# Gate projections in other banks, an output projection that begins with high parts, and single waits reordered

**Profiler page.** One profiled execution on the slowest core, in us unless ns is written; L12 is line 12 of the kernel. 1 busy time (PEld: TensorE's weight loads), 2 busy tenths in 40 slices (PEclk: granted clock), 3 DMA queues, 4 the chain that ended last, 5 costly groups with the idle time before them and its releaser, 6 DMA issues.

```text
span 775.4 us, 11681 instructions
## 1 busy us (share of the span) xinstructions
PE 754.1 (97%) x3876; PEld 613.2 (79%) x3876; DVE 484.0 (62%) x888; ACT 408.5 (53%) x816; POOL 454.8 (59%) x262
## 2 busy tenths in 40 slices
PE   6999999999999999998999999999999999999998
PEld 6787888888888788887887888777777777777676
DVE  4777868585858768595951022366666666666756
ACT  7565663738274564838531243355555555555641
POOL 6466685748494876747845335754554546555261
PEclk9999999999999999999999999999999999999999
DMA  8267565654625455543632323323223122231002
GB/s 262 59 205 169 179 141 168 158 165 108 205 69 142 156 137 175 149 164 89 212 109 89 109 82 104 109 80 87 66 86 105 55 84 62 92 105 40 15 1 109
DMA packets 100197, 91.11 MB, mean 118 GB/s; under 512 B 5456, under 2 KB 87728, under 8 KB 97080
## 3 DMA queue, kind: packets, MB, share of 16 engines
q1 hardware_dynamic: 95760, 66.99, 29.5%
q10 hardware_dynamic: 4264, 23.50, 10.0%
q0 software_dynamic: 128, 0.05, 0.0%
HBM read 88.13 MB, written 2.39 MB: 117 GB/s over the span
## 4 chain that ended last, share of the span: by engine, by line
PE 75%; DVE 12%; ACT 5%; issue 5%; POOL 3%; DVEq 0%; ACTq 0%; POOLq 0%
PE bank L1569 61%; DVE c_acc L1115 5%; PE bank L1722 2%; PE bank L1696 2%; PE bank L1829 2%; PE bank L1708 1%; POOL w_lo L511 1%; PE bank L1859 1%; POOL stat L502 1%; PE bank L1670 1%; ACT c_acc L720 1%; PE bank L1683 1%; ACT w_hi L673 1%; DVE tmp L1166 1%; DVE BT L1130 1%
## 5 line engine op out<-in xcount | busy, mean ns | idle before, releaser
L511 POOL TENSOR_TENSOR w_lo<-w_raw,w_hi 128x1024 fp32r<-128x1024 f32 x104 | 258.8, 2491 | 219.1 <-ACT w_hi L673 218.8
L1569 PE MATMUL bank<-hn_hi,w_hi 128*128 128x512 f32 x376 | 150.8, 401 | 3.1 <-DVE BT L1130 3.1
L1569 PE MATMUL bank<-hn_hi,w_lo 128*128 128x512 f32 x376 | 146.9, 391 | 0.0
L1569 PE MATMUL bank<-hn_lo,w_hi 128*128 128x512 f32 x376 | 146.5, 390 | 0.0
L673 ACT CAST w_hi<-w_raw 128x1024 fp32r<-128x1024 f32 x104 | 108.3, 1044 | 71.6 <-PE bank L1569 66.0
L1569 PE MATMUL bank<-w_hi,hn_hi 128*128 128x512 f32 x320 | 128.4, 401 | 3.4 <-DVE hn_lo L1230 2.5
L1569 PE MATMUL bank<-w_hi,hn_lo 128*128 128x512 f32 x320 | 125.1, 391 | 0.0
L1569 PE MATMUL bank<-w_lo,hn_hi 128*128 128x512 f32 x320 | 124.6, 389 | 0.0
L1115 DVE SCALAR_TENSOR_TENSOR c_acc<-bank,par,c_acc 128x510 f32<-128x510 f32 (+1 forms) x128 | 95.9, 749 | 26.8 <-ACT c_acc L720 17.7
L1569 PEld LDWEIGHTS bank<-hn_hi,w_hi 128*128 128x128 f32 x376 | 70.7, 188 | 19.6 <-issue 4.5
L1569 PEld LDWEIGHTS bank<-hn_hi,w_lo 128*128 128x128 f32 x376 | 70.6, 188 | 15.2
(11 more groups left out here) (246 smaller groups left out, 1246.3 us busy)
## 6 DMA issues: line engine op xcount, KB each, us to landing
w_raw<-in_ssd_w_in SPq DMA_DIRECT2D x48, 512.0 KB, 4.4
w_raw<-in_attn_w_in SPq DMA_DIRECT2D x64, 256.0 KB, 3.1
rows<-acs_rows ACTq DMA_DIRECT2D x14, 1024.0 KB, 6.3
edec<-exp_rows ACTq DMA_DIRECT2D x16, 512.0 KB, 6.4
w_raw<-in_ssd_w_out SPq DMA_DIRECT2D x16, 512.0 KB, 3.7
w_raw<-in_attn_w_out SPq DMA_DIRECT2D x16, 256.0 KB, 3.1
wbias<-bias_rows SPq DMA_DIRECT2D x8, 448.0 KB, 4.0
rows<-in_x SPq DMA_DIRECT2D x4, 512.0 KB, 5.2
```

What stands on the lines that cost most here:

```text
L511: nc.gpsimd.tensor_tensor(w_lo[:, s, :], w_raw[:, s, :], f32(w_hi[:, s, :]), ALU.subtract)\
L1569: ins = T.matmul(dst, a[i], b[j], start=first and n == 0, stop=last and n == 2)
```

**Old kernel.**

| | before |
|---|---|
| median of three runs | 778.48 us (777.66 to 779.48) |
| the profiled execution's own time | 777.15 us |
| its span, first to last instruction | 775.4 us |
| mean granted TensorE clock | 0.999 |
| TensorE busy | 754.1 us (97%), 3876 products |
| TensorE weight load busy | 613.2 us (79%) |
| VectorE busy | 484.0 us (62%) |
| ScalarE busy | 408.5 us (53%) |
| GpSimd busy | 454.8 us (59%) |
| DMA | 91.11 MB, mean 118 GB/s |

**Task.**

```python
def ssd_mixer(h, ...):
    proj = h @ w_in
    z, xbc, dt = jnp.split(proj, [SSD_D_INNER, SSD_D_INNER + SSD_CONV_DIM], axis=-1)
    xbc = jax.nn.silu(conv(xbc) + conv_b)                  # depthwise, 5 taps
    xs, bm, cm = jnp.split(xbc, ...)
    dt = jax.nn.softplus(dt + dt_bias)
    y = direction(0, False) + direction(1, True) + xs * d_skip
    y = rmsnorm(y * jax.nn.silu(z), norm_w)
    return y @ w_out

def direction(...):                                        # in chunks of 128
    y_diag = einsum('bclgn,bcsgn,bgrcls,bcsgrp->bclgrp', C, B, L, X)   # G = C B^T, weighted by L
    states = einsum('bcsgn,bgrcs,bcsgrp->bcgrpn', B, decay_states, X)
    prev = scan over the chunks
    y_off = einsum('bclgn,bcgrpn,bgrcl->bclgrp', C, prev, exp(a_cs))
    return y_diag + y_off

def diff_attn_mixer(h, ...):
    q, k, v, z = split(h @ w_in)                           # q, k are RMS-normalised per head
    o = (softmax(q0 k0 + bias) - lam * softmax(q1 k1 + bias)) @ v
    return (rmsnorm(o, subln) * (1 - lam_init) * jax.nn.silu(z)) @ w_out
```

**Change tried.** The gate projections of slots 0 and 1 go to bank 5 (that of G) and bank 4 (until now that of the B transposes), and the B transposes to bank 1; the last group keeps its B transposes in bank 4 and its slot 1 in bank 1. The waits of the projections, of G and of the states follow. The first output unit does the high rows' products with both parts of the weights for all four row blocks, then the low rows'. In the last iteration the high and low parts of the first gated tiles come earlier and in another order, and GpSimd's split waits for the first two low parts. The first attention head's last unit works row block by row block, and ScalarE copies each when it is done. The stores of the decay rows go from ScalarE's queue to SP's. The softplus' exponential is written to a bank. GpSimd does the last squares ahead of a split, and one split near the end waits for `qk_ready`.

```diff
@@ banks
+        u_part = bank[5][:, 0:NC * 2 * HEADS]
...
-            return bank[ssd_unit(m, half, slot).c % 2]
+            if slot == 1 and not (isinstance(m, int) and m * 2 + half == GROUPS - 1):
+                return bank[4]
+            return bank[5] if slot == 0 else bank[ssd_unit(m, half, slot).c % 2]
+        def bt_bank(g):
+            return bank[4 if isinstance(g, int) and g == GROUPS - 1 else 1]
@@ SP
             ssd_loads(0, 0, range(3))
+            sp.wait_ge(rows_sb, 1)
+            sp.dma_start(acs_rows, tmp[0:2 * HEADS, :]).then_inc(rows_out, 16)
+            sp.wait_ge(erows_sb, 1)
+            for d in range(2):
+                sp.dma_start(exp_rows.rearrange("i (q d) l -> d q i l", d=2)[d],
+                             sq[d * HEADS:(d + 1) * HEADS, 0, :]).then_inc(erows_out, 16)
             load_rows(sp, 0)
@@ GpSimd
+                        if slot == 0 and last_g:
+                            pool.wait_ge(gs_done, 2)
                         split_lo(ssd_unit(m, half, slot).plus(AHEAD))
...
             for n in range(UNITS_O1):
+                if n == 6:
+                    squares(GROUPS - 1)
                 split_lo(fixed(U_O1 + n + AHEAD))
                 if n == 1:
                     bias_table()
                 if n == 6:
-                    squares(GROUPS - 1)
                     pool.wait_ge(ssq_sb, 1)
...
+            pool.wait_ge(qk_ready, AH)
             split_lo(fixed(U_O2 + 3))
@@ ScalarE
-            nc.scalar.activation(flat(dtb), flat(dtb), ACT.Exp, scale=-1.0).then_inc(sp_a, 1)
+            nc.scalar.activation(u_part, flat(dtb), ACT.Exp, scale=-1.0).then_inc(sp_a, 1)
...
-                for r in ((0,) if first else () if last_g else (2,),
-                          (1, 2, 3) if first else (2, 3) if last_g else (3,), (), (), (), ())[slot]:
+                for r in ((0,) if first else (2,), (1, 2, 3) if first else (3,), (), (), (), ())[slot]:
                     exps(g, r)
...
                     if slot == 1 and last_g:
+                        gated_hi(0)
                         evacuate(m, half, slot)
-                        gated_hi(0)
                         gated_hi(1)
                         copy_b(GROUPS - 1)
                         split_hi(ssd_unit(m, half, slot).plus(AHEAD))
+                        gated_hi(2)
+                        gated_hi(3)
...
+                            if isinstance(it, int) and it == 0 and c < NC - 1:
+                                act.wait_ge(row_mm, c + 1)
+                            elif isinstance(it, int) and it == 0:
+                                act.wait_ge(unit_done, U_AT + UPH)
                             nc.scalar.activation(qkvz[:, c, :], bank[c][:, :], ACT.Copy,
@@ VectorE
-            V.tensor_scalar(flat(xdw), flat(dtb), 1.0, None, ALU.add).then_inc(sp_v, 1)
+            V.tensor_scalar(flat(xdw), u_part, 1.0, None, ALU.add).then_inc(sp_v, 1)
...
-                    if slot >= 2 and last_g:
+                    if slot > 2 and last_g:
                         gated_lo(2 * slot - 2)
                         gated_lo(2 * slot - 1)
...
-                    if scan and slot < 2 and not first and not (slot == 1 and last_g):
+                    if scan and slot < 2 and not first:
                         pair_sums(m * 2 + half, ((0, 1), (2,))[slot])
+                    if slot == 1 and last_g:
+                        gated_lo(0)
                     if slot in slots and slot < 2:
                         silu(m, half, slot)
                     if slot == 1 and last_g:
-                        gated_lo(0)
-                        gated_lo(1)
-                        pair_sums(GROUPS - 1, (2,))
+                        for t in range(1, 4):
+                            gated_lo(t)
@@ TensorE
                 pe.wait_ge(lo_done, u.u + 1)
-                if isinstance(m, int) and u.u < SLOTS:
+                if slot == 0:
+                    after(pe, off_used, (m * 2 + half) * 4)
+                    if isinstance(m, int) and m == 0 and half == 0:
+                        pe.wait_ge(erows_sb, 1)
+                elif isinstance(m, int) and u.u < SLOTS:
                     after(pe, silu_done, u.u - 3)
-                else:
+                elif slot > 1 or isinstance(m, int) and m * 2 + half == GROUPS - 1:
                     pe.wait_ge(silu_done, u.u - 1)
...
-                    pe.wait_ge(silu_done, g * SLOTS + 4)
+                    pe.wait_ge(silu_done, g * SLOTS + 5)
                     for c in range(NC):
-                        ins = T.transpose(bank[4][:, c * P:(c + 1) * P], BT[:, c * P:(c + 1) * P], ident[:, :])
+                        ins = T.transpose(bt_bank(g)[:, c * P:(c + 1) * P], BT[:, c * P:(c + 1) * P], ident[:, :])
...
                 if slot == 2:
+                    if not last_g:
+                        pe.wait_ge(silu_done, g * SLOTS + 6)
                     pe.wait_ge(xdec_done, g * 2 + 2)
...
+            def out_first(u):
+                w = tuple(t[:, u.slot, 0:512] for t in (w_hi, w_lo))
+                pe.wait_ge(gs_hi, 1)
+                for c in range(NC):
+                    for j in range(2):
+                        T.matmul(bank[c][:, :], gated(0, c)[0], w[j], start=j == 0, stop=False)
+                pe.wait_ge(gs_done, 1)
+                for c in range(NC):
+                    T.matmul(bank[c][:, :], gated(0, c)[1], w[0], start=False, stop=False)
+                pe.wait_ge(gs_done, 2)
+                w = tuple(t[:, u.slot, 512:1024] for t in (w_hi, w_lo))
+                for c in range(NC):
+                    ins = product(bank[c][:, :], gated(1, c), w, False, False)
+                ins.then_inc(unit_done, 1)
...
+            def first_rows(u):
+                pe.wait_ge(lo_done, u.u + 1)
+                for c in range(NC):
+                    for kk in range(2):
+                        w = tuple(t[:, u.slot, kk * 512:kk * 512 + 512] for t in (w_hi, w_lo))
+                        ins = product(bank[c][:, :], col(hn, KT - 2 + kk, c), w, False, kk == 1)
+                    ins.then_inc(row_mm if c < NC - 1 else unit_done, 1)
```

More of the change, by code:

```diff
@@ L257, in build @@
             sem("ot_hi"), sem("ot_lo"))
+        row_mm = sem("row_mm")
         out_mm, res_done, out_done = sem("out_mm"), sem("res_done"), sem("out_done")
@@ L769, in copy_b @@
                 after(act, st_done, g * 3)
-                nc.scalar.copy(B_nat[:, :, :].rearrange("p c w -> p (c w)"), bank[4][:, :])\
+                nc.scalar.copy(B_nat[:, :, :].rearrange("p c w -> p (c w)"), bt_bank(g)[:, :])\
                     .then_inc(x_nat_in, 1)
@@ L844, in _ @@
             nc.scalar.activation(sq[0:2 * HEADS, 0, :], bank[5][0:2 * HEADS, :], ACT.Exp).then_inc(erows_sb, 1)
[L845 to L850, removed]
             tanh(-1, 1, 3)
@@ L871, in _ @@
                     squares(GROUPS - 1)
-                for t in range(2 * n + 2, min(2 * n + 4, GT)):
+                for t in range(2 * n + 2 if n else GT, min(2 * n + 4, GT)):
                     gated_hi(t)
@@ L952, in stage_ops @@
                     if has(0):
-                        act.wait_ge(unit_done, it * UPH + (U_AT + UPH))
+                        if not (isinstance(it, int) and it == 0):
+                            act.wait_ge(unit_done, it * UPH + (U_AT + UPH))
                         after(act, tqk_done, it * 2)
@@ L1092, in _ @@
             dve.wait_ge(sp_a, 2)
-            V.tensor_scalar(flat(xdw), flat(dtb), 1.0, None, ALU.add).then_inc(sp_v, 1)
+            V.tensor_scalar(flat(xdw), u_part, 1.0, None, ALU.add).then_inc(sp_v, 1)
             dve.wait_ge(sp_v, 2)
-            own(V.scalar_tensor_tensor(flat(etot), flat(xdw), 1.0, flat(dtb), ALU.subtract, ALU.subtract))
+            own(V.scalar_tensor_tensor(flat(etot), flat(xdw), 1.0, u_part, ALU.subtract, ALU.subtract))
             own(V.reciprocal(flat(dtb), flat(xdw)))
@@ L1749, in out_unit @@
                     pe.wait_ge(ssq_sb, 1)
-                out_half(u, 4 * hf, kp, kp == UNITS_O1 // 2 - 1, ready=gs_done if hf == 0 else None)
+                if n == 0:
+                    out_first(u)
+                else:
+                    out_half(u, 4 * hf, kp, kp == UNITS_O1 // 2 - 1, ready=gs_done if hf == 0 else None)
             def next_t(k):
@@ L1917, in head_iteration @@
                         pe.wait_ge(hT_lo, KT)
-                    head_unit_part(head_unit(m, half, s // 2), (m * 2 + 1 + half) * NC, s // 2, s % 2)
+                    if it == 0 and s > 5:
+                        if s == 6:
+                            first_rows(head_unit(m, half, 3))
+                    else:
+                        head_unit_part(head_unit(m, half, s // 2), (m * 2 + 1 + half) * NC, s // 2, s % 2)
                     if it == 0 and s == 1:
```

**Estimate beforehand.** TensorE was taken to bound the kernel, busy 754.1 of 775.4 us. Terms 3.1 + 2.2 + 1.4 + 0.3 + 1.0 gave 8.0 us at best, cut to 6.5 for returning VectorE waits: 772.0 us, between 769.0 and 776.2.

**After the run.** Change in run time: -1.2%.

The changed kernel took 769.13 us (median of four runs, 768.96 to 769.22) against 778.38 us before (four runs, 777.66 to 779.48), so it is 9.25 us faster by the medians. The measured ratio is 0.9879 with a 95% interval of 0.9864 to 0.9894 (the two medians alone give 0.9881). The profiled executions tell a little less: the span fell from 775.4 to 767.5 us, by 7.9. The clock accounts for part of the difference: before's later executions had a mean granted TensorE clock between 0.995 and 1.000 and spans from 775.4 to 778.3 us (775.4 to 775.8 where it was 1.000), while all four of the changed kernel had 1.000 and 767.2 to 767.5, so that at equal clock the change is worth about 8.2 us, an estimate from these spans.

The account below looks back on a forecast made before the run.

Parts of the forecast that it names:

- The gate projections in other banks: Group loop: six waits of the first gate projection for the B stream's silu vanish with its new bank; all 3.1 us counted.
- what a wait costs beyond the idle time shown for it: TensorE: each wait costs some 0.16 us more than its row says; 1.6 us on ten waits, 1.0 counted.
- The faster start-up I count as none: Start of the kernel: the faster start-up was counted as no gain.
- The wait at the end for the attention weights (am): Near the end: the delayed GpSimd split may return 0.3 us of the 1.6 us on am.
- The output projection's waits for the low parts of the gated tiles (hn_lo): Output products: high parts come first, later low parts are made earlier; 2.2 of 2.5 us counted.
- The waits for the first head's projections (qkvz, 0.87 us) and for the last squares (sq_acc, 0.82): First head finished row by row, squares ahead of a split: most of 0.9 and the 0.8 us, 1.4 together.
- the sum of 8.0: Whole kernel: 3.1 + 2.2 + 1.4 + 0.3 + 1.0 = 8.0 us gained at best.
- what would return on VectorE: VectorE, whose order changes too: some gains return as waits, so 6.5 us was taken instead of 8.0.
- The way by which I feared the opposite: States in seven groups wait some 0.9 us each, delayed split holds the end 2 us: 780 us; slower had chance 0.04.

**Why the prediction was right in direction and too small.**

The forecast was 772.0 us, 6.5 below before; the kernel took 769.13, 9.25 below. That is at the very edge of the range given (769.0 to 776.2): the median lies 0.13 us inside it, while 0.9879 of 778.38 us is 768.96, just outside. The direction and the main mechanism held: TensorE is busy nearly all the time, no product was added or removed, and the time fell with its waits. Of the 7.9 us by which the span fell, 4.7 are idle time of TensorE and 3.2 busy time, though the products are the same, since part of what a wait costs is recorded as busy: a product behind a wait takes 0.47 us against the usual 0.39. The main cause of the outcome is that waits of TensorE ended earlier or vanished; the largest part is the six waits for the B stream's silu, 3.1 us in the list before and none after. With the banks alone put back they returned (3.8 us) and the span grew by 3.2 us (the median time by 4.3).

The sum failed in its terms, in both directions, so it is partly luck that it came this near. By the starts of the same products in both traces:

- The gate projections in other banks were priced at 3.1 us and most of 1.0 for what a wait costs beyond the idle time shown for it. The loop of groups gained 2.2 us net. The waits did vanish, and the unseen price was larger than assumed: an iteration with a wait of 0.61 us took 43.28 us and one with none 42.39, so 0.89 were lost, 0.28 beyond the wait shown; I had added 0.16. But the waits for the states' running sum grew from 0.6 to 3.0 us. They are not a price of the shared banks: VectorE's multiplication of the states stood behind GpSimd, and TensorE, which came earlier, now met it; with GpSimd's squares and one split held back until the sum was done, and the banks left as changed, they were 0.2 us, every iteration took 42.4 us, and the span at full clock fell by another 3.3 us.
- "The faster start-up I count as none" is the step that failed most, a term put at nothing without a reason. The start gained 2.2 us up to group 0's products from states. With the exponential of the softplus alone put back in SBUF the kernel took 770.39 us, 1.26 more. The mechanism is the add that follows: it took 1.99 us from SBUF beside GpSimd's split (before), 0.42 from a bank, and 0.29 from SBUF again when the split was held until it was done (769.19 us). The other 0.9 us came after ScalarE no longer issued the stores of the decay rows; that they are its cause is argued from the trace and stays open.
- The wait at the end for the attention weights (am) was expected to return 0.3 us of its 1.6 through the delayed split, with no working given. It gave 1.1: with that delay alone taken out the kernel took 770.12 us, 0.99 more, and the normalisation of the last head took 3.39 us instead of 1.22.
- The output projection's waits for the low parts of the gated tiles (hn_lo), 2.5 us, were priced at 2.2 and gave 0.1. They became a wait of 0.9 for the last gate's silu, whose bank the first output unit takes, and one of 1.5 for the last pair sum, behind two low parts that took 4.72 us beside two splits. With those splits held back until four low parts were made, the two took 1.42 us, that wait was gone, and the span at full clock fell by 1.8.
- The waits for the first head's projections (qkvz, 0.87 us) and for the last squares (sq_acc, 0.82) were priced at 1.4 us together and gave 1.12 and 1.07: both vanished whole, with 0.25 us each beyond the wait shown. Only the traces show this; neither was tried alone.
- From the sum of 8.0 I took 1.5 off for what would return on VectorE. Much did return, but start and end gave more than that. The parts by the traces, 2.2 + 2.2 + 0.1 + 1.1 + 0.1 + 1.1 + 1.1, make the 7.9 us of the spans.
- The last 1.3 us to the measured 9.25 were traced to no step of the change: before's profiled execution was among its shortest (777.15 us against a median of 778.38), and most of before's later executions had a lower mean granted clock (0.995 to 0.999) and spans up to 778.3 us, while the changed kernel's four all had 1.000.

The way by which I feared the opposite, states in seven groups that wait for the second gate's silu in their shared bank and an end held up by the delayed split, did not come: no wait of the states for a silu stands in the list after, and the end gained.

**What to carry to other kernels.**

When TensorE is the bound and waits of half a microsecond are left, look at how long each VectorE instruction takes, not only at what waited: an instruction that is held up is recorded as busy and long (0.68 against 2.4 us for the same multiplication), so the list of waits blames the tile it writes. Where such an instruction has only SBUF operands and stands next to GpSimd work, move an operand to a bank or hold the GpSimd work back for it; here four of the five such places tried were worth or cost 1.0 to 3.3 us, and the fifth nothing that the time shows. And price the removal of a wait at what the iteration loses: that was the wait shown plus 0.25 to 0.3 us ahead of the 128x512 products of a projection, but only 0.1 more ahead of the 128x128 products from states (a wait of 0.85 us made an iteration of 43.32 out of 42.39). Then ask who is next in line when TensorE arrives earlier.

**What the runs showed of the hardware.**

VectorE and GpSimd stood in each other's way in all five places looked at: the add of 1 on SBUF (1.99 us against 0.29), the normalisation with two SBUF inputs (3.39 against 1.22), the multiplication of states (up to 2.83 against 0.68), two low parts (4.72 against 1.42) and a product at the start (0.72 against 0.42). Each time VectorE's instruction ended 0.1 to 1.1 us after GpSimd's. In four of the five that was its own free length less 0.13 to 0.14 us (0.16 of 0.29, 0.29 of 0.42, 0.55 of 0.68, 1.08 of 1.22), so by these rows nearly all of its work was done after GpSimd had ended; for the last low part it was 0.55 of 0.74. Instructions that read a bank beside one SBUF tile kept their length: the steps of the convolution in the changed kernel took 0.74 to 0.75 us both in the 81 cases beside GpSimd and in the 47 without. That a VectorE instruction with two SBUF inputs contends with a GpSimd instruction that reads SBUF is what the Trainium skill, "SBUF — State Buffer", section "Who interferes with whom", states; these rows agree.

TensorE's granted clock fell early in two of the profiled executions. In that of the run with the delay near the end taken out it was 0.53 from 15 to 17 us and 0.61 from 17 to 19, that is near the lower of its two levels (1.2 and 2.4 GHz), after a wait of 1.40 us that ended at 14.31:

```profile
15.00:17.00 2.00, 2.00 (x5) 1.62 (x6) 2.00 (x4) 2.00 (x5) 1.40 (x1) 0.53 0.99 276
17.00:19.00 2.00, 2.00 (x7) 1.53 (x7) 1.77 (x3) 2.00 (x3) 0.65 (x1) 0.61 0.79 214
```

That execution's span was 769.9 us, and 768.3 to 768.4 in the other three at a mean clock of 0.999 or 1.000, so it was 1.5 us longer; by group 0's products from states it was 1.3 us behind the changed kernel (73.20 against 71.88). The same wait of 1.4 us stands in the changed kernel's trace without a fall of the clock, and whether the change has a part in how often it falls stays open: with the splits of the last group alone held back, two of four executions had a mean clock of 0.997 and took 1.6 us more, without a trace that shows where; the changed kernel had none such of four.
